# Expert fetches of a decoder layer split into u halves and v halves, with a semaphore for each

## The chip, the cores and the metric

The kernel runs on one core of one Trainium2 chip. The metric is the device time of one execution in microseconds; the median of three runs is quoted, and beside it the time of the one execution that was profiled.

## What is computed

One hybrid decoder layer on 512 tokens of width 1024: token mixing by gated linear attention and stick-breaking attention, a LayerNorm, then PEER channel mixing, then another LayerNorm. Nearly all bytes belong to PEER. For each token and each of 8 heads the best 16 of 16384 experts are chosen, so 128 experts a token; each expert has a u row and a v row of 1024 floats:

```
for a block of 128 tokens (xb), with chosen experts ib and softmax gates gb:
    u = expert_u[ib]
    h = gelu(einsum('tkd,td->tk', u, xb))
    v = expert_v[ib]
    out = einsum('tk,tkd->td', gb * h, v)
```

## The kernel before, in words

The tokens stand in four blocks of 128, one token per partition. A block has 128 slots (8 heads x 16 experts); slot number m runs from 0 to 511 over the four blocks. The table `experts` in HBM has 16384 rows of 2048 floats, a row's u in its first half and its v in the second. For one slot the kernel gathers one row for each of the 128 tokens, 128 rows of 8 KB (1 MB), into one of eight places of the ring buffer (`rows`, `RING = 8`, line 381).

What is done with a slot:

- GpSimd (POOL) issues the gather (line 592) into place `s = m % 8`. Before it, it waits until the slot eight before has been used up: until its matmuls are done (`v_done`, line 590), or, for slots that VectorE adds, until its add is done (`add_done`, line 588). At every sixteenth slot it also waits for the routing of that head (`routed`, line 582). The gather increments `landed[s]` by 16 when all of it is there.
- VectorE takes the dot product of the u half with the token's x1 (`dot`, lines 1325 to 1332), two slots to a step, after waiting for `landed[s]` (line 1329). The product overwrites the u half.
- ScalarE applies gelu to the two dots (line 1085), scales them by the gates (line 1089) and, for slots that TensorE sums, builds a diagonal matrix of the weights (line 1095).
- TensorE multiplies the diagonal with the v half, in 2 matmuls in the code (line 847, `values`), and accumulates in PSUM over the block; 412 of the 512 slots go this way. The other 100 are summed by VectorE (line 1344, `add`), as `is_added` says.

The order of all work is one list written by the program, `PLAN` (`make_plan`, lines 279 to 313), which TensorE, ScalarE, VectorE and SyncE each walk for their own steps. A tick of it holds the dots of two slots, then the routing and attention steps that were put at this tick, then `weigh`, `values` and the `add` of the tick before:

```
plan.append(("dots", g))
plan += wins[b][0][t]
plan += [("weigh", g), ("values", g)]
if g:
    plan.append(("add", g - 1))
```

POOL walks the slots in order, independent of the list. The queues of SyncE load the weights (`w_in`, `w_out`, `w_query`), which share the DMA engines with the gathers. In the first 139 us the projections and the first block's attention are computed, and the ring holds weights; in the first two blocks' ticks the attention of the later blocks is worked in, and in the first three the routing of the block that follows.

Of the kernel before, what the change touches and what calls it, by code (L numbers as in the profile page):

```python
# [12 lines left out]
D = 1024  # L13
# [15 lines left out]
RING = 8  # L29
# [17 lines left out]
def is_added(b, i):  # L47

    if b == 0 and i < SHARED:
        return i % 2 == 1  # L50
    if b == 1 and 24 <= i < SHARED_1:
        return i % 8 in (1, 4, 6)
    return 24 <= i < SLOTS - 8 and i % 8 in ADDED[b]
# [271 lines left out]
def hybrid_layer(nc, x, xT, w_in, w_gate, b_gate, gains, w_out, ln, w_query, keysT, experts, out):  # L325
    ctx = ExitStack()
    with ctx:
        def sb(name, shape, dt=F32):
            return ctx.enter_context(nc.sbuf_tensor(name, shape, dt))

        def sem(name):
            return ctx.enter_context(nc.semaphore(name))
# [37 lines left out]
        idx = sb("idx", [P, 2 * SLOTS], U32)  # L370
# [10 lines left out]
        rows = [ring[:, i * 2 * D:(i + 1) * 2 * D] for i in range(RING)]  # L381
# [31 lines left out]
        def wT(n):  # L413
# [46 lines left out]
            sem(n) for n in ("x1T_done", "x1T_copied", "q_done", "q_copied", "qT_done", "qT_copied", "sc_done",  # L460
                             "sc_copied", "best_ready", "gexp", "routed"))
        landed = [sem(f"landed{i}") for i in range(RING)]
        dot_done, wt_done, diag_done, v_done, add_done, acc_made, ffn_done, var2, rstd2, y_ready, stored = (
            sem(n) for n in ("dot_done", "wt_done", "diag_done", "v_done", "add_done", "acc_made", "ffn_done", "var2",
                             "rstd2", "y_ready", "stored"))
# [87 lines left out]
        @block.gpsimd  # L553
        def _(pool):
            g = nc.gpsimd
            st = Steps(pool, pool_steps)
            g.memset(ident[:], 0.0)
            g.memset(neg_one[:], -1.0)
            g.memset(neg_tri[:], -1.0)
            g.memset(neg_mask[:], 0.0)  # L560
            g.memset(chunk_mask[:], 1.0)
            g.memset(carry, 1.0)
            st(g.iota(iota16[:], [[1, TOPK]], base=0, channel_multiplier=0, allow_small_or_imprecise_dtypes=True))
            st.wait()
            g.affine_select(out=ident[:], in_=ident[:], compare_op=ALU.not_equal, fill=1.0, base=0,
                            pattern=[[-1, P]], channel_multiplier=1)
            g.affine_select(out=neg_tri[:], in_=neg_tri[:], compare_op=ALU.is_ge, fill=0.0, base=0,
                            pattern=[[-1, P]], channel_multiplier=1)
            g.affine_select(out=neg_mask[:], in_=neg_mask[:], compare_op=ALU.is_gt, fill=MASKED, base=0,
                            pattern=[[1, P]], channel_multiplier=-1)  # L570
            g.memset(carry.rearrange("p (c t) -> p c t", t=GC)[:, :, 0:1], 0.0)
            st(g.affine_select(out=chunk_mask[:], in_=chunk_mask[:], compare_op=ALU.is_ge, fill=0.0, base=0,
                               pattern=[[1, P]], channel_multiplier=-1))
            st.wait()
            g.affine_select(out=chunk_mask[:, GC:P], in_=chunk_mask[:, GC:P], compare_op=ALU.is_ge, fill=0.0, base=-GC,
                            pattern=[[0, GC]], channel_multiplier=1).then_inc(made, 1)

            free = {0: TILE_AT["vs", 0], 2: TILE_AT["vg", NB - 1], 4: TILE_AT["gg", 0], 6: TILE_AT["vg", NB - 1]}
            for n in range(NB * SLOTS):
                b, i, s = n // SLOTS, n % SLOTS, n % RING  # L580
                if i % TOPK == 0:
                    pool.wait_ge(routed, n // TOPK + 1)
                if n in free:
                    pool.wait_ge(proj_done, free[n] + 1)
                if n >= RING:
                    m = n - RING
                    if is_added(m // SLOTS, m % SLOTS):
                        pool.wait_ge(add_done, ADDS[m])
                    else:
                        pool.wait_ge(v_done, VALS[m])  # L590
                col = (b % 2) * SLOTS + i
                g.indirect_dma_start(rows[s], None, experts, bass.IndirectOffsetOnAxis(  # L592
                    ap=idx[:, col:col + 1], axis=0)).then_inc(landed[s], 16)

        @block.tensor
        def _(pe):
# [54 lines left out]
            def decay(_):  # L651
                pe.wait_ge(ev_done, TILE_AT["a", 0] + 1)
                for hp in range(2):
                    t.matmul(bank[7 - hp][:], wg[:, hp * P:(hp + 1) * P], aT, start=True, stop=True).then_inc(u_ready, 1)

            def turn_keys(_):
                pe.wait_ge(qk_ready, 1)
                pe.wait_ge(made, 1)
                pe.wait_ge(u_abs, 2)
                for b in range(NB):  # L660
                    for hp in range(2):
                        n = 2 * b + hp
                        mm = t.transpose(bank[6 + n // 4][:, (n % 4) * P:(n % 4 + 1) * P],
                                         kgT[:, hp, b * P:(b + 1) * P], ident[:])
                        if n % 4 == 3:
                            mm.then_inc(kst_T, 1)
# [167 lines left out]
            def values(g):  # L834
                b, i0 = g // TICKS, g % TICKS * GROUP
                if b and i0 == 0:
                    pe.wait_ge(ffn_done, b)
                if not b and i0 == 0:
                    pe.wait_ge(ev_done, len(TILES))
                for i in range(i0, i0 + GROUP):  # L840
                    if is_added(b, i):
                        continue
                    m = b * SLOTS + i
                    s = m % RING
                    pe.wait_ge(diag_done, VALS[m])
                    for n in range(2):
                        mm = t.matmul(bank[n][:], diag[:, s, :], rows[s][:, D + n * 512:D + (n + 1) * 512],  # L847
                                      start=VALS[m] == (VALS[b * SLOTS - 1] if b else 0) + 1, stop=i == SLOTS - 1,
                                      skip_group_check=True)
                    mm.then_inc(v_done, 1)  # L850
# [40 lines left out]
        def _(act):  # L891
# [48 lines left out]
            def decay_log(_):  # L940
                act.wait_ge(bg_in, 16)
                exp_and_log()
                for hp in range(2):
                    act.wait_ge(u_ready, hp + 1)
                    a.activation(ecum[:, hp, :], bank[7 - hp][:], ACT.Abs, bias=bg[:, hp:hp + 1]).then_inc(u_abs, 1)  # L945
                act.wait_ge(u_abs, 2)
                st(a.activation(ecum, ecum, ACT.Exp, scale=-1.0))
                st.wait()
                a.activation(ecum, ecum, ACT.Ln, bias=1.0).then_inc(decay_logged, 1)
# [190 lines left out]
        def _(dve):  # L1140
# [193 lines left out]
            def add(g):  # L1334
                b, i0 = g // TICKS, g % TICKS * GROUP
                for i in range(i0, i0 + GROUP):
                    if is_added(b, i):
                        m = b * SLOTS + i
                        s = m % RING
                        dve.wait_ge(wt_done, g + 1)  # L1340
                        dve.wait_ge(acc_made, b + 1)
                        if ADDS[m] > 1:
                            dve.wait_ge(add_done, ADDS[m] - 1)
                        v.scalar_tensor_tensor(out=acc[:], in0=rows[s][:, D:2 * D], scalar=wts[:, s:s + 1], in1=acc[:],  # L1344
                                               op0=ALU.mult, op1=ALU.add).then_inc(add_done, 1)
# [95 lines left out]
```

## Time and profile before

| | us |
|---|---|
| median of three runs | 1578.4 |
| lowest and highest run | 1577.1, 1583.98 |
| profiled execution | 1572.79 |
| its span, first to last instruction | 1570.8 |

Shares of the span in which the engines are busy: TensorE matmuls 82%, VectorE 71%, GpSimd 39%, ScalarE 37%. The granted clock of TensorE is 0.95 in the mean. HBM is read with 386 GB/s over the span. A row of the instruction groups shows: line, engine, operation, what is written from what, shape, count, then busy time and mean ns of one, then the idle time of the engine just before it and what ended it.

### The profile page before, as it was taken

Reading aid. Unit: us, or ns where it says so; the run is one execution under the profiler, and the core shown is the slowest. Engines: PE = TensorE matmul, PEld = TensorE weight load, DVE = VectorE, ACT = ScalarE, POOL = GpSimd, SP = SyncE. Lnnn points to the kernel's source line nnn. Section 1 sums busy time; section 2 is a strip of 40 time slices with the busy share of each in tenths; the row PEclk is TensorE's granted clock in tenths of the full one; section 3 lists DMA queues with packets and bytes.
Section 4 is the critical chain, followed back from the end, with each engine's and each line's share of the span. In section 5 each row is a group of like instructions: output and inputs, shape, how many; then the busy total and the mean of one; then the engine's idle time right before and its main releaser. Section 6 shows DMA issues by size and latency. Waiting matters only on the chain.

```text
span 1570.8 us, 12378 instructions
## 1 busy us (share of the span) xinstructions
PE 1289.1 (82%) x3588; PEld 625.1 (40%) x3588; DVE 1112.8 (71%) x2460; ACT 587.1 (37%) x1604; POOL 610.9 (39%) x529
## 2 busy tenths in 40 slices
PE   8997999979789899789676888778876777777775
PEld 3454455444345444444343344444422332232222
DVE  0226778967788777887897776787888866767644
ACT  0322323464456355443243333333333433333322
POOL 0001333445344344443344443444455354444440
PEclk9998999999899999999889999999989899999998
DMA  8446999999999999999999999999999999999995
GB/s 287 170 168 246 393 399 398 408 418 414 415 410 412 414 420 401 402 408 409 405 383 419 416 416 416 411 413 383 411 422 421 398 420 421 423 421 421 422 421 214
DMA packets 118900, 607.50 MB, mean 387 GB/s; under 512 B 11681, under 2 KB 37297, under 8 KB 53169
## 3 DMA queue, kind: packets, MB, share of 16 engines
q0 software_dynamic: 73728, 536.90, 83.1%
q1 hardware_dynamic: 45104, 69.82, 12.5%
q8 instruction: 28, 0.46, 0.1%
q14 instruction: 40, 0.32, 0.1%
HBM read 604.59 MB, written 2.10 MB: 386 GB/s over the span
## 4 chain that ended last, share of the span: by engine, by line
PE 41%; DMA 39%; DVE 9%; issue 5%; ACT 4%; POOL 2%; DVEq 0%; SPq 0%; POOLq 0%; ACTq 0%
DMA ring<-in_experts_dram,idx 38%; PE bank L847 18%; PE bank L815 5%; PE bank L617 4%; DVE ring L1331 3%; PE bank L646 3%; PE bank L787 2%; POOL ring L592 2%; PE bank L614 2%; PE bank L648 2%; DVE acc L1344 2%; DMA wst<-in_w_query_dram 2%; ACT small L1089 1%; ACT diag L1095 1%; PE bank L693 1%
## 5 line engine op out<-in xcount | busy, mean ns | idle before, releaser
L847 PE MATMUL bank<-ring,diag 128*128 128x512 f32 x1648 | 814.0, 638 | 232.2 <-ACT diag L1095 222.9
L592 POOL DMA_INDIRECT ring<-in_experts_dram,idx x512 | 608.0, 1187 | 929.7 <-PE bank L847 556.5
L847 PEld LDWEIGHTS bank<-ring,diag 128*128 128x128 f32 x1648 | 315.2, 201 | 662.9 <-ACT diag L1095 332.4
L1331 DVE CUSTOM_DVE_ANT_0 ring<-ring,linear_sb 128x1024 f32<-128x1024 f32 x256 | 309.8, 1222 | 167.1 <-DMA ring<-in_experts_dram,idx 166.0
L1331 DVE CUSTOM_DVE_ANT_0 ring<-ring,x_first 128x1024 f32<-128x1024 f32 x256 | 308.0, 1221 | 124.7 <-DMA ring<-in_experts_dram,idx 123.5
L1085 ACT ACTIVATE small<-small 128x2 f32<-128x2 f32 x256 | 52.1, 203 | 651.7 <-DVE small L1331 651.2
L1095 ACT ACTIVATE diag<-ident,small 128x128 f32<-128x128 f32 x412 | 148.4, 396 | 8.4
L1344 DVE SCALAR_TENSOR_TENSOR acc<-ring,small,acc 128x1024 f32<-128x1024 f32 x100 | 127.8, 1278 | 5.1 <-DVE small L1321 5.0
L1089 ACT ACTIVATE small<-small 128x1 f32<-128x1 f32 x512 | 122.8, 287 | 8.4
L900 ACT ACT_TABLE_LOAD x52 | 66.7, 1283 | 88.7 <-DVE small L1293 32.5
L815 PE MATMUL bank<-wst,x1T 128*128 128x256 f32 x384 | 89.1, 386 | 0.7 <-DMA wst<-in_w_query_dram 0.7
L815 PEld LDWEIGHTS bank<-wst,x1T 128*128 128x128 f32 x384 | 74.2, 194 | 20.6 <-issue 11.0
L1085 ACT ACT_TABLE_LOAD x51 | 65.4, 1283 | 0.9
L617 PE MATMUL bank<-ring 128*128 128x512 f32 x112 | 50.2, 595 | 0.0
L1331 DVE DVE_READ_ACCUMULATOR2_ANT small<- 128x1 f32 x512 | 42.0, 82 | 0.0
L1148 DVE TENSOR_SCALAR ln<-bank,bg 128x512 f32<-128x512 f32 x2 | 1.4, 747 | 52.5 <-ACT acc L945 52.5
L787 PE MATMUL bank<-wst,ogT 128*128 128x512 f32 x80 | 36.0, 593 | 0.0
L1275 DVE MAX8 small<-rt 128x8 f32<-128x128 f32 (+1 forms) x96 | 32.6, 339 | 3.3
L614 PE MATMUL bank<-ring,wst 128*128 128x512 f32 x64 | 29.3, 621 | 6.4 <-DMA wst<-in_w_in_dram 6.4
L617 PEld LDWEIGHTS bank<-ring 128*128 128x128 f32 x112 | 20.6, 190 | 24.7 <-issue 24.7
L815 PE MATMUL bank<-wst,stick_sb 128*128 128x256 f32 x128 | 28.9, 379 | 0.0
L1270 DVE MAX8 small<-rt 128x8 f32<-128x128 f32 (+1 forms) x80 | 27.5, 344 | 1.2
(181 smaller groups left out, 1008.0 us busy)
## 6 DMA issues: line engine op xcount, KB each, us to landing
wst<-in_w_query_dram SPq DMA_DIRECT2D x24, 1024.0 KB, 24.0
wst<-in_w_out_dram SPq DMA_DIRECT2D x12, 1024.0 KB, 11.0
ring<-in_w_in_dram SPq DMA_DIRECT2D x4, 2048.0 KB, 10.4
wst<-in_w_in_dram SPq DMA_DIRECT2D x8, 1024.0 KB, 13.6
ring<-in_experts_dram,idx POOLq DMA_INDIRECT x512, 12.1
ring<-in_xT_dram SPq DMA_DIRECT2D x4, 512.0 KB, 7.0
wst<-in_w_in_dram SPq DMA_DIRECT2D x4, 512.0 KB, 7.8
wst<-in_w_in_dram SPq DMA_DIRECT2D x1, 2048.0 KB, 9.2
```

The costliest lines, as they stand in the source:

```text
L592: g.indirect_dma_start(rows[s], None, experts, bass.IndirectOffsetOnAxis(ap=idx[:, col:col + 1], axis=0)).then_inc(landed[s], 16)
L614: mm = t.matmul(bk[:], w_buf[g][:, k, j * P:(j + 1) * P], xT_sb[:, k, :], start=k == 0, stop=k == KC - 1)
L617: mm = t.matmul(bk[:], xT_sb[:, k, j * P:(j + 1) * P], w_buf[g][:, k, :], start=k == 0, stop=k == KC - 1)
L787: mm = t.matmul(bank[MIX_BANKS[m][half]][:], oT, wo[:, k, half * 512:(half + 1) * 512], start=q == MIX_ORDER[b][0] and k == 0, stop=q == M ...
L815: mm = t.matmul(bank[ROUTE_BANK][:, i * QW:(i + 1) * QW], x1T_of[m][:, k, :], wq[:, k, :], start=k == 0, stop=k == KC - 1)
L847: mm = t.matmul(bank[n][:], diag[:, s, :], rows[s][:, D + n * 512:D + (n + 1) * 512], start=VALS[m] == (VALS[b * SLOTS - 1] if b else 0) + ...
L900: act.preload_act_table_set("natural_log_exp_and_others")
L1085: st(a.activation(acts[:, s0:s0 + GROUP], dots[:, s0:s0 + GROUP], ACT.Gelu))
L1089: ins = a.activation(wts[:, s:s + 1], acts[:, s:s + 1], ACT.Copy, scale=gates[:, col:col + 1])
L1095: a.activation(diag[:, s, :], ident[:], ACT.Copy, scale=wts[:, s:s + 1]).then_inc(diag_done, 1)
L1331: ins = v.tensor_tensor_reduce(u, u, x_sb[b], 1.0, 0.0, ALU.mult, ALU.add, dots[:, s:s + 1])
L1344: v.scalar_tensor_tensor(out=acc[:], in0=rows[s][:, D:2 * D], scalar=wts[:, s:s + 1], in1=acc[:], op0=ALU.mult, op1=ALU.add).then_inc(add_ ...
```

## The change

Each gather of 128 rows of 2048 floats becomes two gathers of 128 rows of 1024 floats from the same indices: first the u halves into the first half of the place, then the v halves into the second, at an offset of 1024 elements. The u gather increments `landed[s]`, the v gather a new semaphore `landed_v[s]`. Both follow one wait for the place. The dots wait for `landed[s]` as before. Waits for `landed_v[s]` are added before the matmuls of a slot on TensorE and before the adds on VectorE.

```diff
         landed = [sem(f"landed{i}") for i in range(RING)]
+        landed_v = [sem(f"landed_v{i}") for i in range(RING)]
...
                 col = (b % 2) * SLOTS + i
-                g.indirect_dma_start(rows[s], None, experts, bass.IndirectOffsetOnAxis(
-                    ap=idx[:, col:col + 1], axis=0)).then_inc(landed[s], 16)
+                for half, done in ((0, landed), (1, landed_v)):
+                    g.indirect_dma_start(rows[s][:, half * D:(half + 1) * D], None, experts, bass.IndirectOffsetOnAxis(
+                        ap=idx[:, col:col + 1], axis=0), element_offset=half * D).then_inc(done[s], 16)
...
                     s = m % RING
+                    pe.wait_ge(landed_v[s], 16 * (m // RING + 1))
                     pe.wait_ge(diag_done, VALS[m])
...
                         dve.wait_ge(wt_done, g + 1)
+                        dve.wait_ge(landed_v[s], 16 * (m // RING + 1))
                         dve.wait_ge(acc_made, b + 1)
```

## Rows read from the trace of the kernel before

**Rows 1.** The page: busy time of each engine, DMA share and rate in 40 slices.
```profile
PE 1289.1 (82%) x3588; PEld 625.1 (40%) x3588; DVE 1112.8 (71%) x2460; ACT 587.1 (37%) x1604; POOL 610.9 (39%) x529
...
DMA  8446999999999999999999999999999999999995
GB/s 287 170 168 246 393 399 398 408 418 414 415 410 412 414 420 401 402 408 409 405 383 419 416 416 416 411 413 383 411 422 421 398 420 421 423 421 421 422 421 214
```

**Rows 2.** Three stretches: length and busy us of each engine, clock, DMA.
```profile
core 0: us, PE busy (x) PEld busy (x) DVE busy (x) ACT busy (x) POOL busy (x), PEclk, DMA share, GB/s
150.00:300.00 150.00, 146.99 (x477) 78.90 (x474) 122.28 (x255) 52.58 (x144) 56.33 (x45) 0.98 1.01 400
300.00:900.00 600.00, 500.35 (x1490) 255.42 (x1489) 468.60 (x1016) 270.89 (x700) 254.95 (x210) 0.94 1.01 410
900.00:1541.00 641.00, 491.54 (x1165) 219.20 (x1163) 467.99 (x1066) 223.05 (x681) 288.57 (x250) 0.94 1.01 415
```

**Rows 3.** DMA queues from 1300 to 1400 us: packets, MB, share of 16 engines.
```profile
q0 software_dynamic: 5782, 42.13, 101.3%
```

**Rows 4.** The page: the chain that ended last, shares by engine and line.
```profile
PE 41%; DMA 39%; DVE 9%; issue 5%; ACT 4%; POOL 2%; DVEq 0%; SPq 0%; POOLq 0%; ACTq 0%
DMA ring<-in_experts_dram,idx 38%; PE bank L847 18%; PE bank L815 5%; PE bank L617 4%; DVE ring L1331 3%; PE bank L646 3%; PE bank L787 2%; POOL ring L592 2%; PE bank L614 2%; PE bank L648 2%; DVE acc L1344 2%; DMA wst<-in_w_query_dram 2%; ACT small L1089 1%; ACT diag L1095 1%; PE bank L693 1%
```

**Rows 5.** The gathers: their group on the page, then line 592 by itself.
```profile
L592 POOL DMA_INDIRECT ring<-in_experts_dram,idx x512 | 608.0, 1187 | 929.7 <-PE bank L847 556.5
...
L592 POOL DMA_INDIRECT ring<-in_experts_dram,idx x512: 932/939/1986, 139.4 to 1540.5; - x171
  PE bank L847: 556.5, 297
  DVE acc L1344: 180.5, 64
DMA to landing us min/median/max: 5.8/12.1/21.3
```

**Rows 6.** Timeline of POOL, 140 to 149 us: first and last of seven.
```profile
140.77 0.94 POOL L592 DMA_INDIRECT ring<-in_experts_dram,idx  x1 [0.30 <-issue]
...
148.22 0.94 POOL L592 DMA_INDIRECT ring<-in_experts_dram,idx  x1 [0.31 <-issue]
```

**Rows 7.** Timelines of POOL and VectorE from 1357 us: start, length, instruction.
```profile
1357.86 1.35 POOL L592 DMA_INDIRECT ring<-in_experts_dram,idx  x1 [2.33 <-PE bank L847]
1359.57 0.94 POOL L592 DMA_INDIRECT ring<-in_experts_dram,idx  x1 [0.36 <-PE bank L847]
...
1357.18 1.22 DVE L1331 CUSTOM_DVE_ANT_0 ring<-ring,linear_sb 128x1024 f32<-128x1024 f32 x1
...
1358.32 1.22 DVE L1331 CUSTOM_DVE_ANT_0 ring<-ring,linear_sb 128x1024 f32<-128x1024 f32 x1
```

**Rows 8.** The gathers of line 592 alone in the three stretches: POOL busy us.
```profile
150.00:300.00 150.00, 56.33 (x45) 0.98 1.01 400
300.00:900.00 600.00, 254.95 (x210) 0.94 1.01 410
900.00:1541.00 641.00, 288.57 (x250) 0.94 1.01 415
```

**Rows 9.** DMA queues from 1565 to 1571 us, the last store of the output.
```profile
q1 hardware_dynamic: 144, 0.52, 21.5%
```

**Rows 10.** Line 1331, the dots: min/median/max ns, first and last start, waits.
```profile
L1331 DVE CUSTOM_DVE_ANT_0 ring<-ring,linear_sb x256: 1203/1224/1274, 535.6 to 1553.9; 128x1024 f32<-128x1024 f32 x128
...
  DMA ring<-in_experts_dram,idx: 289.5, 237
```

**Rows 11.** The page: groups between a dot and its matmuls on ScalarE.
```profile
L1085 ACT ACTIVATE small<-small 128x2 f32<-128x2 f32 x256 | 52.1, 203 | 651.7 <-DVE small L1331 651.2
L1095 ACT ACTIVATE diag<-ident,small 128x128 f32<-128x128 f32 x412 | 148.4, 396 | 8.4
...
L1089 ACT ACTIVATE small<-small 128x1 f32<-128x1 f32 x512 | 122.8, 287 | 8.4
```

**Rows 12.** The page: the queue of the gathers, packets, MB, share of 16 engines.
```profile
q0 software_dynamic: 73728, 536.90, 83.1%
```

## The prediction, made before the change was run

> **What bounds the kernel now.** I began with the page's busy line and its slices [rows 1]: no engine is full, TensorE is busy for 82% of the span and POOL for 39%, but the DMA engines show a 9 in nearly every slice from the fourth on, at some 400 to 420 GB/s. Then I cut the span at 300 and 900 us, where the load of TensorE changes [rows 2]. From 150 to 300 us TensorE is busy for 147.0 of 150 us and 45 fetches are issued, one per 3.33 us. From 300 to 900 us there are 210, one per 2.86 us. From 900 to 1541 us there are 250, one per 2.56 us, and there the DMA engines move 415 GB/s. A quiet stretch shows what a fetch costs them: between 1300 and 1400 us, 5782 packets fill 101.3% of 16 engines x 100 us, so 280 ns a packet, and 9 packets per engine (8 rows and a completion) make 2.52 us per fetch [rows 3]. So the last stage runs at the pace of the DMA engines (2.52 of 2.56 us). The chain that ended last says it too: 38% of the span are expert fetches, the rest mostly TensorE [rows 4].
>
> The second thing to read is the issuer, POOL. It issues 512 gathers of 1187 ns on the mean, and between them it waits 556.5 us for TensorE and 180.5 us for VectorE to free a slot [rows 5]. Those idle times are harmless now; the question is how much of them a second gather per slot leaves.
>
> **What the change removes, adds and moves.** The bytes stay the same, and both halves of a slot are still issued after the same wait for the slot (line 590 or 588), so no transfer is requested earlier. What changes:
>
> 1. *512 gathers more on POOL.* Seven gathers early on stand back to back with nothing to wait for: 0.94 us each and 0.30 us before the next, a pitch of 1.24 us [rows 6]. The 0.30 us are there although every second one of them has no wait in the code, so the second half of a slot pays them too. A gather is one instruction for 128 rows, whatever the length of a row, so I charge a half as a whole. The mean of 1187 ns is above 0.94 us, and the reason can be read in one place [rows 7]: a gather starting at 1357.86, while a dot product runs on VectorE from 1357.18 to 1358.40, takes 1.35 us; it ends 0.94 us after a moment that lies 0.13 us before the dot's end. The dot that starts next (1358.32) does not lengthen it, nor does the gather lengthen the dot (1.22 us), and the gather that starts at 1359.57, just after that dot, takes 0.94 us. So a gather that meets a running dot waits for its end first. By stage the mean gather takes 56.33/45 = 1.252, 254.95/210 = 1.214 and 288.57/250 = 1.154 us [rows 8].
>
>  Two gathers per slot at such means, with 0.305 us before each, need 3.11, 3.04 and 2.92 us per slot. Against the present pace: 3.11 below 3.33, so nothing in the first stage (TensorE still sets it); 3.04 against 2.857 x 210 = +38 us; 2.92 against 2.564 x 250 = +89 us. Together **+127 us**. The whole gives the same: 1024 x (1.187 + 0.305) = 1528 us, where the first and last gather start 1401 us apart [rows 5]. POOL becomes the bound from about 300 us on; the ring is then refilled the moment POOL comes round, its waits for TensorE go to nearly nothing.
>
> 2. *Less meeting of dots.* The dots and adds are as many as before but lie in a longer time, so a gather meets fewer. The surplus over 0.939 us, for two gathers a slot, is 2 x 210 x 0.275 = 116 us and 2 x 250 x 0.215 = 108 us; with stages some 5% and 11% longer it falls by 6 + 12 = **-18 us**.
>
> 3. *The DMA engines* get 16 row packets of 4 KB and 2 completions per slot in place of 8 of 8 KB and 1. The nearest row for 4 KB is the last store of the output, 128 rows of 4 KB with 16 completions, in the other direction: 21.5% of 16 x 6 us over 16 engines is 1.29 us a transfer, so 2.58 us per slot instead of 2.52 [rows 9]. 0.06 x 460 slots = +28 us if the DMA engines set the pace; behind POOL at 2.9 us it costs **0**. If that cover goes, it is the price of the first rival.
>
> 4. *Dots wait for the u half alone.* VectorE now waits 289.5 us for fetches [rows 10]. In a short queue a u half lands about 1.25 us earlier than the whole. The dots could start sooner, but a slot freed sooner only waits for POOL: **0** in the middle. At the end it shows. The last gather starts at 1540.5 and the last dot at 1553.9, 13.4 us later, because some four fetches stood queued (median to landing 12.1 us, shortest 5.8 us) [rows 5, 10]. With POOL as the bound the queue is short: the last u lands some 5.8 - 1.25 = 4.5 us after its gather, which is about 3 us after the last v gather. That saves about **-10 us** of the tail.
>
> 5. *New waits.* TensorE waits for the v half before 412 slots' matmuls; behind it stand the other slots and the routing work. VectorE waits in front of 100 adds (line 1344). Between the landing of u and the first use of v lie a dot (1.22 us), the gelu (0.20), two scalings (2 x 0.29) and the diagonal (0.40) [rows 11], 2.4 us; the v half lands one gather pitch (1.24 to 1.5 us) later. So both waits find their semaphore up, **0**. A wait instruction itself costs at most the 0.30 us between two gathers, 412 x 0.3 = 124 us on TensorE, which is idle for 150 of 641 us in the last stage [rows 2]; that is the upper bound and it is hidden; below, nothing.
>
> Sum: 127 - 18 - 10 = +99 us on the profiled execution's 1572.8 us (span 1570.8): 1672. The median of the runs, 1578.4, lies 5.6 us above the profiled execution, so **1677 us** as a median. The bounds of the term that carries it: with every gather at 1.24 us (no dot met) POOL needs 2.49 us a slot, under the DMA engines, and the first term vanishes; with every gather at the first stage's 1.252 us, POOL needs 3.11 us throughout and the term is 53 + 137 = +190 us. I take the stage means, because the dots go on throughout, at any phase. The forecast's own range is 1630 to 1715.
>
> **A rule weighed.** The gather's row says 0.94 + 0.30 us of POOL per gather, whatever follows. The Trainium skill, "DMA: Bandwidth & Descriptors", section on the anatomy of one DMA on the gpsimd path, calls descriptor generation a small part of a fixed cost that is mostly completion latency. By that rule the second gather would cost POOL little, and the sum would be the first rival's.
>
> **Rivals.**
> *The DMA engines stay the bound.* If gathers interleave with the dots so that few meet one (a POOL pitch under 2.56 us per slot, so a mean gather under 0.98 us), the first term goes and the packets' +28 us remain: 1601 profiled, 1606 as a median. For it: in the first gathers the pitch is 1.24 us. Against: in no stage is the mean under 1.15 us. Chance 0.12.
> *A half gather costs half.* On the other side: if a gather's time followed its bytes, POOL would need no more than now and the earlier dots would count. The decisive point is a gather of 0.6 us. The gain is bounded by what the DMA engines are short of 422 GB/s: 400, 410 and 415 GB/s in the three stages [rows 2] make 8 + 17 + 11 = 36 us; less 28 us for the packets, -8 us: 1570. For it: no row shows a gather of shorter rows. Against: the 144 packets per gather stay [rows 12], 73728 over 512. Chance 0.05. The Trainium skill, "Perfetto Trace Analysis", section on DMA optimizations, says that splitting may let work start sooner where the DMA engines are generally idle; here their rows show them at 1.01 of their time.
> *More dots are met.* If u landings, which now follow POOL's own rhythm, put a dot in the way of each gather, it is 3.11 us per slot everywhere: +190 - 10 us, 1758. For it: a dot that starts at a landing is tied to a gather's start. Against: the thinning of point 2. Chance 0.13.
>
> **How the numbers follow.** Forecast 0.70, rivals 0.12, 0.05 and 0.13. The range 1605 to 1735 takes in the first rival and the lower part of the third; it leaves out the second and the most of the third. About 0.5% (8 us) can be told from no change here. Faster by more: half of the second rival, 0.03; within it: 0.03; slower: 0.94.
>
> **What would show it.** Right: 1024 gathers on the issuing line with a mean of 1.1 to 1.2 us and a POOL busy for about 70% of the span (with its 0.30 us gaps nearly full after 300 us); the gaps before gathers put down to "issue" and not to TensorE; DMA share near 0.9 in the late slices and about 365 GB/s; landings of some 5 to 6 us. First rival: DMA share still 1.01 with 4 KB packets of 160 to 165 ns. Second: gathers of 0.6 us. Third: gathers of 1.25 us or more in the last stage. It is wrong if POOL still waits for TensorE for hundreds of microseconds.

## The result, and the profile after

The changed kernel takes 1666.4 us (median; 1661.5 to 1668.5) where the kernel before takes 1577.8 us in the same comparison. The ratio is 1.0553, 95% interval 1.0525 to 1.0581: slower by 5.5%, about 89 us. The profiled execution took 1664.59 us with a span of 1662.5 us, 91.7 us more than the span before.

The page of the changed kernel, first the busy line, the slices of POOL and of the DMA engines, then the chain that ended last and the group of the gathers (they stand on line 594 now):

```profile
PE 1335.1 (80%) x3588; PEld 644.2 (39%) x3588; DVE 1119.0 (67%) x2460; ACT 586.2 (35%) x1604; POOL 1157.4 (70%) x1041
...
POOL 0004777767887777777778778777777777777773
...
DMA  8556999999999999999999999999999999999995
GB/s 281 184 170 259 386 390 395 405 406 404 396 379 379 406 409 389 372 392 397 372 369 353 405 407 352 407 366 383 356 375 373 378 393 380 383 403 388 371 385 220
...
POOL 33%; PE 30%; DMA 17%; issue 12%; DVE 4%; ACT 3%; POOLq 0%; DVEq 0%; SPq 0%; ACTq 0%
POOL ring L594 33%; DMA ring<-in_experts_dram,idx 16%; PE bank L850 12%; PE bank L619 3%; PE bank L817 3%; PE bank L650 3%; PE bank L616 2%; PE bank L648 2%; DVE ring L1334 1%; ACT small L1092 1%; PE bank L789 1%; PE bank L709 1%; ACT diag L1098 1%; PE bank L695 1%; PE bank L724 1%
...
L594 POOL DMA_INDIRECT ring<-in_experts_dram,idx x1024 | 1154.6, 1127 | 481.6 <-issue 288.2
```

POOL was 2% of the chain [rows 4] and is 33% now, with most of the 12% "issue" its own gaps between gathers. A busy share of 70% looks like room. It is not, as line 594 by itself shows, first the idle times before a gather and their number, then the landings:

```profile
L594 POOL DMA_INDIRECT ring<-in_experts_dram,idx x1024: 932/940/1994, 140.7 to 1639.0; - x171
...
  issue: 288.2, 945
...
  PE bank L850: 44.0, 70
  DVE acc L1348: 12.6, 8
...
DMA to landing us min/median/max: 5.1/6.9/15.3
```

945 of 1024 gathers start 0.3 us after the one before, with nothing to wait for. The waits for TensorE and VectorE, 556.5 and 180.5 us before [rows 5], are 44.0 and 12.6 us, and part of those is the same 0.3 us. From the first to the last gather it takes 1498.3 us instead of 1401.1; gathers of 1127 ns and gaps of about 0.305 us make up 1467 of them, 1024 x 1.432.

The gathers alone by stage (busy time of POOL and their number, to be held against [rows 8]):

```profile
150.00:300.00 150.00, 112.67 (x94) 0.97 1.02 393
300.00:900.00 600.00, 461.04 (x395) 0.92 1.01 388
900.00:1541.00 641.00, 496.34 (x459) 0.90 1.00 384
```

Two gathers are a slot, so 47, 197.5 and 229.5 slots: one per 3.19, 3.04 and 2.79 us, where it was 3.33, 2.86 and 2.56. The first stage did not get slower, the last lost most. The first number behind the counts is TensorE's granted clock, a mean over stretches at its two levels (1.2 and 2.4 GHz); in the last stage it is 0.90, where it was 0.94, with TensorE busy for 475.54 us of the stage, where it was 491.54 [rows 2]. The lower clock does not set the pace: over the whole span the gathers wait for TensorE 44.0 us, gaps of 0.3 us included. And the mechanism by which gathers meet dots, in the timeline of POOL and VectorE:

```profile
1360.22 1.49 POOL L594 DMA_INDIRECT ring<-in_experts_dram,idx  x1 [0.30 <-issue]
...
1362.01 0.94 POOL L594 DMA_INDIRECT ring<-in_experts_dram,idx  x1 [0.30 <-issue]
...
1362.43 1.23 DVE L1334 CUSTOM_DVE_ANT_0 ring<-ring,linear_sb 128x1024 f32<-128x1024 f32 x1 [1.53 <-DMA ring<-in_experts_dram,idx]
1363.25 1.21 POOL L594 DMA_INDIRECT ring<-in_experts_dram,idx  x1 [0.30 <-issue]
...
1364.77 0.94 POOL L594 DMA_INDIRECT ring<-in_experts_dram,idx  x1 [0.30 <-issue]
```

The dot waits for its u half, starts at 1362.43 and runs to 1363.66. The gather that was issued at 1363.25 is held until shortly before that end and takes 1.21 us; the next takes 0.94 us again. The gather that started at 1362.01 was running when the dot began, and neither is longer for it: 0.94 and 1.23 us. Idle time of VectorE ahead of its dots is no room here: POOL feeds it.

### The profile page after: what moved, and what is told of

Read it like the earlier page. It is cut to its first block, busy times and chain, and to the rows that moved or that the text cites. A ratio compares the mean times of both kernels' runs of the same rounds, so it can differ in the third digit from the quotient of the medians.

```text
span 1662.5 us, 13397 instructions
## 1 busy us (share of the span) xinstructions
PE 1335.1 (80%) x3588; PEld 644.2 (39%) x3588; DVE 1119.0 (67%) x2460; ACT 586.2 (35%) x1604; POOL 1157.4 (70%) x1041
## 4 chain that ended last, share of the span: by engine, by line
POOL 33%; PE 30%; DMA 17%; issue 12%; DVE 4%; ACT 3%; POOLq 0%; DVEq 0%; SPq 0%; ACTq 0%
POOL ring L594 33%; DMA ring<-in_experts_dram,idx 16%; PE bank L850 12%; PE bank L619 3%; PE bank L817 3%; PE bank L650 3%; PE bank L616 2%; PE bank L648 2%; DVE ring L1334 1%; ACT small L1092 1%; PE bank L789 1%; PE bank L709 1%; ACT diag L1098 1%; PE bank L695 1%; PE bank L724 1%
## 5 line engine op out<-in xcount | busy, mean ns | idle before, releaser
L594 POOL DMA_INDIRECT ring<-in_experts_dram,idx x1024 | 1154.6, 1127 | 481.6 <-issue 288.2
L850 PE MATMUL bank<-ring,diag 128*128 128x512 f32 x1648 | 853.2, 664 | 285.4 <-ACT diag L1098 275.5
L850 PEld LDWEIGHTS bank<-ring,diag 128*128 128x128 f32 x1648 | 329.7, 210 | 737.6 <-issue 716.0
```

The costliest lines, as they stand in the source:

```text
L594: g.indirect_dma_start(rows[s][:, half * D:(half + 1) * D], None, experts, bass.IndirectOffsetOnAxis(ap=idx[:, col:col + 1], axis=0), elem ...
```

## The experiments

My theory: POOL's issuing sets the pace (two gathers a slot, each about 0.94 us plus 0.3 us, more when a dot is running). The rival had become stronger by the profile after: the DMA engines still show a 9 in every slice at some 380 GB/s, so 4 KB packets might simply be slow, and POOL's row only its consequence.

**Fewer bytes, as many gathers.**

```diff
-                for half, done in ((0, landed), (1, landed_v)):
-                    g.indirect_dma_start(rows[s][:, half * D:(half + 1) * D], None, experts, ...
+                for half, done, width in ((0, landed, D), (1, landed_v, 256)):
+                    g.indirect_dma_start(rows[s][:, half * D:half * D + width], None, experts, ...
```

Expected:

> The changed kernel, but the second gather of a slot fetches only the first 256 of the 1024 floats of each v row (the rest of v is left as it lies in the ring). Still 1024 gathers with as many packets, 5/8 of the bytes. If POOL's issuing sets the pace (theory 1): POOL still needs 2 x (1.13 + 0.31) = 2.87 us per slot from the ninth slot on, so 1640 to 1670 us, with the DMA engines half idle. If the DMA engines set it because 4 KB packets are slower than they look (theory 2, 2.7 us of packets per slot at a share of 1.00): the packets of a slot fall to about 1.75 us and the time falls to that of TensorE and POOL's waits, under 1560 us.

Measured: 1696.6 us, one time. With 5/8 of the expert bytes the kernel is no faster, it is slower, so the DMA engines do not set the pace. The page, DMA slices and rate, then the group of the gathers:

```profile
DMA  8546788979877876788777877776777767677774
GB/s 284 186 152 227 251 271 278 321 240 326 270 231 245 280 250 221 240 290 285 222 244 258 269 241 242 228 221 216 221 218 229 234 200 222 212 229 236 224 224 152
...
L594 POOL DMA_INDIRECT ring<-in_experts_dram,idx x1024 | 1211.8, 1183 | 460.1 <-issue 287.4
```

The time is above my range as well. The gathers went from 1127 to 1183 ns, 57 us over 1024 of them, more than the 30 us by which this time lies above the changed kernel's. Its timeline shows why:

```profile
1363.06 0.94 POOL L594 DMA_INDIRECT ring<-in_experts_dram,idx  x1 [0.31 <-issue]
1363.91 1.23 DVE L1334 CUSTOM_DVE_ANT_0 ring<-ring,linear_sb 128x1024 f32<-128x1024 f32 x1 [1.97 <-DMA ring<-in_experts_dram,idx]
1364.31 1.65 POOL L594 DMA_INDIRECT ring<-in_experts_dram,idx  x1 [0.30 <-issue]
...
1366.27 0.95 POOL L594 DMA_INDIRECT ring<-in_experts_dram,idx  x1 [0.31 <-issue]
...
1367.16 1.23 DVE L1334 CUSTOM_DVE_ANT_0 ring<-ring,linear_sb 128x1024 f32<-128x1024 f32 x1 [2.01 <-DMA ring<-in_experts_dram,idx]
1367.52 1.69 POOL L594 DMA_INDIRECT ring<-in_experts_dram,idx  x1 [0.30 <-issue]
```

The queue is shorter (a landing takes 4.5 us in the median, where it took 6.9), and in both slots shown the dot starts 0.4 us ahead of a later second gather and holds it for 0.7 us. Such stretches are not the rule: with every second gather held like that, the mean would be (0.94 + 1.65)/2 = 1.30 us and not 1.183. This is the mechanism of my third rival.

**A second gather of 64 bytes a row, the 8 KB fetch left whole.** The edit is shown against the kernel before; `spare` is a small buffer that nobody reads, and the waits for `landed_v` are those of the changed kernel.

```diff
                 g.indirect_dma_start(rows[s], None, experts, bass.IndirectOffsetOnAxis(
                     ap=idx[:, col:col + 1], axis=0)).then_inc(landed[s], 16)
+                g.indirect_dma_start(spare[:, s, :], None, experts, bass.IndirectOffsetOnAxis(
+                    ap=idx[:, col:col + 1], axis=0)).then_inc(landed_v[s], 16)
```

Expected:

> The kernel before with its 8 KB gather whole, and after each a second gather of 64 bytes a row into a spare buffer; dots wait for the whole fetch. Theory 1 (a gather costs POOL the same whatever it carries): POOL needs as much as in the changed kernel, 1650 to 1685 us, second gathers of 1.1 to 1.2 us. Theory 2 (DMA packets): 8 x 11 + 9 ns, some 0.1 us of packets more in a slot of 2.52 us, so at most 1578 + 45 = 1623 us. If a gather's time followed its bytes, the second would take well under 0.6 us and the time would stay under 1600.

Measured: 1651.0 us, ratio 1.0447 (1.0407 to 1.0488). The groups of the two gathers:

```profile
L594 POOL DMA_INDIRECT ring<-in_experts_dram,idx x512 | 576.2, 1125 | 325.6 <-DVEq L1328 136.2
L596 POOL DMA_INDIRECT spare<-in_experts_dram,idx x512 | 569.0, 1111 | 156.2 <-issue 155.3
```

64 bytes a row cost POOL 1111 ns, 8 KB a row 1125. A gather's time does not follow its bytes, and the second gather by itself, with the rows still fetched in packets of 8 KB, brings some 72 of the 89 us. That disposes of the rival of the half gather at half price.

**The second gather with 16 rows instead of 128.** The edit is shown against the kernel with the second gather of 64 bytes a row.

```diff
-                g.indirect_dma_start(spare[:, s, :], None, experts, bass.IndirectOffsetOnAxis(
-                    ap=idx[:, col:col + 1], axis=0)).then_inc(landed_v[s], 16)
+                g.indirect_dma_start(spare[0:16, s, :], None, experts, bass.IndirectOffsetOnAxis(
+                    ap=idx[0:16, col:col + 1], axis=0)).then_inc(landed_v[s], 16)
```

Expected:

> As the kernel with a second gather of 64 bytes a row, but the second gather takes 16 rows instead of 128. If POOL's time is for the instruction: gathers of 0.94 us and more again, 1635 to 1665 us. If it is for the rows: the second gather takes 0.12 us plus a fixed part and the time falls below 1610 us, towards 1580.

Measured: 1628.5 us, ratio 1.0324 (1.0261 to 1.0387), a little below the range for "the instruction" and far above that for "the rows". Line 596 and line 594 by themselves, min/median/max ns:

```profile
L596 POOL DMA_INDIRECT spare<-in_experts_dram,idx x512: 842/880/1897, 141.3 to 1606.0; - x171
```
```profile
L594 POOL DMA_INDIRECT ring<-in_experts_dram,idx x512: 945/952/1999, 139.9 to 1604.7; - x171
```

An eighth of the rows saves some 70 ns in the median. Nearly all of a gather's time on POOL is for the instruction.

**Dots that hinder no gather, split and unsplit.**

```diff
-                    ins = v.tensor_tensor_reduce(u, u, x_sb[b], 1.0, 0.0, ALU.mult, ALU.add, dots[:, s:s + 1])
+                    ins = v.tensor_reduce(dots[:, s:s + 1], u, AX_X, ALU.add)
```

Expected of the split kernel with this edit, and of the kernel before with it:

> The changed kernel with each dot product replaced by a sum over the u row (one operand in SBUF instead of two; the product with x1 is left out), about as long on VectorE. Theory 1 with its second part (a gather waits for the end of a running two-operand instruction): dots hinder no gather any more, a gather takes 0.95 to 1.0 us, POOL needs 2.5 to 2.6 us per slot, and the DMA engines at 2.58 us per slot set the pace again: 1590 to 1620 us. If the 0.19 us above 0.94 have nothing to do with the dots, or the DMA engines set the pace: 1655 to 1675 us.

> The kernel before with the same replacement of dots by sums over the u row. POOL has 637 us of idle time there, so shorter gathers (0.95 to 1.0 us) should give nothing: 1570 to 1582 us by both theories. Under 1560 us it would say that the dots cost something else than POOL's time, and the comparison of the split kernel with and without dots would be off by that.

Measured: split 1601.1 us, ratio 1.0135 (1.0093 to 1.0176); whole 1572.6 us, 0.9959 (0.9942 to 0.9976). The split kernel's page and a piece of its timeline:

```profile
L594 POOL DMA_INDIRECT ring<-in_experts_dram,idx x1024 | 1003.5, 980 | 564.9 <-issue 280.9
L1334 DVE TENSOR_REDUCE small<-ring 128x1 f32<-128x1024 f32 x512 | 613.9, 1214 | 323.5 <-DMA ring<-in_experts_dram,idx 322.0
```
```profile
1358.05 1.22 DVE L1334 TENSOR_REDUCE small<-ring 128x1 f32<-128x1024 f32 x1 [1.34 <-DMA ring<-in_experts_dram,idx]
1358.36 0.94 POOL L594 DMA_INDIRECT ring<-in_experts_dram,idx  x1 [0.30 <-issue]
```

A gather issued 0.3 us into a sum of the same 1.22 us takes 0.94 us. The sum differs from the dot in two things: it reads one operand instead of two, and it writes no product. Two other instructions of the same run tell these apart:

```profile
361.17 0.68 DVE L1195 SCALAR_TENSOR_TENSOR sp_sb<-bank,sp_sb 128x512 f32<-128x512 f32 x1
361.35 0.94 POOL L594 DMA_INDIRECT ring<-in_experts_dram,idx  x1 [0.30 <-issue]
...
1047.61 1.28 DVE L1348 SCALAR_TENSOR_TENSOR acc<-ring,small,acc 128x1024 f32<-128x1024 f32 x1
1048.27 1.44 POOL L594 DMA_INDIRECT ring<-in_experts_dram,idx  x1 [0.31 <-issue]
```

The first writes 512 numbers a partition into SBUF, but one of its two operands lies in PSUM (`bank`); a gather issued 0.18 us into it is not held. The second, the add of a slot, has two operands in SBUF and holds a gather to 0.12 us before its end. So it is two operands in SBUF that hold a gather up, and about two thirds of what the gathers still lose here, above 0.94 us each, is lost behind the adds. Two gathers need 2 x (0.980 + 0.305) = 2.57 us a slot, and the split kernel falls by 65 us to where POOL no longer sets the pace alone: its waits for TensorE and for the adds are back (102.9 and 45.4 us), and in the stage from 900 us the DMA engines move 406 GB/s. What it still loses against the unsplit kernel with sums, 28.5 us, is an upper bound of the price of the smaller packets.

**Every second slot split.**

```diff
+                if s % 2 == 0:
+                    g.indirect_dma_start(rows[s], None, experts, bass.IndirectOffsetOnAxis(
+                        ap=idx[:, col:col + 1], axis=0)).then_inc(landed[s], 16)
+                    continue
                 for half, done in ((0, landed), (1, landed_v)):
...
```

The waits for `landed_v` stand before the split slots alone. Expected:

> Only every second slot is fetched in two halves: 768 gathers. If POOL's pace is the cause (a threshold): three gathers per two slots need 3 x (1.15 + 0.305) = 4.4 us, the DMA engines 2.52 + 2.58 = 5.1 us, so POOL stays hidden and only the packets of 256 slots count, +14 us at most: 1575 to 1600 us. If each further gather costs its share (a sum): half of the loss, 1610 to 1630 us.

Measured: 1585.3 us, ratio 1.0041 (1.0023 to 1.0059). It is a threshold and no sum: half of the further gathers cost 6 us, the other half over 80. The waits of POOL in it show that it again waits for slots (line 594 fetches whole slots, line 598 halves):

```profile
POOL ring L594 <- PE bank L855: 204.9, 130, 8.1
...
POOL ring L598 <- DVE acc L1354: 85.9, 37, 7.0
POOL ring L598 <- PE bank L855: 58.2, 92, 1.9
```

**Dots that wait for both halves.**

```diff
                     dve.wait_ge(landed[s], 16 * (m // RING + 1))
+                    dve.wait_ge(landed_v[s], 16 * (m // RING + 1))
```

Expected:

> The changed kernel with the dots made to wait for both halves again, so that nothing starts earlier than before. If the early dots are worth nothing while POOL sets the pace: 1655 to 1685 us, the same as the changed kernel (1666) within 1%. If they were hiding part of a larger loss, over 1690. A third possibility: a dot that starts at the landing of u lies in the way of a later gather, and moving it by one gather's pitch changes how many gathers meet one; then the mean gather changes from 1.13 us and the time by 1.02 us for each ns of it.

Measured: 1685.1 us, ratio 1.0663 (1.0618 to 1.0707), against 1.0553 (1.0525 to 1.0581) for the changed kernel: the early dots are worth some 19 us by the medians, 17 by the ratios. Line 594 in it:

```profile
L594 POOL DMA_INDIRECT ring<-in_experts_dram,idx x1024 | 1171.3, 1144 | 487.2 <-issue 288.4
```
```profile
L594 POOL DMA_INDIRECT ring<-in_experts_dram,idx x1024: 932/940/1994, 139.0 to 1661.2; - x171
```

The mean gather is 16 ns longer, 17 us over 1024. That is the third possibility of the expectation: moving the dots changes how much the gathers lose behind them. The last gather starts 23.4 us before the end of the span (1684.6 us), as in the changed kernel (23.5 us), so the early dots gain nothing in the tail, the time after the last gather.

**Further waits alone.**

```diff
+                    pe.wait_ge(landed[s], 16 * (m // RING + 1))
                     pe.wait_ge(diag_done, VALS[m])
...
                         dve.wait_ge(wt_done, g + 1)
+                        dve.wait_ge(landed[s], 16 * (m // RING + 1))
```

Expected:

> The kernel before with nothing but further waits: TensorE before the matmuls of a slot and VectorE before an add wait once more for the whole fetch, which the dots have already seen. All theories put these at nothing: 1570 to 1586 us. Over 1595 would mean that the new waits were a part of the loss.

Measured: 1578.6 us, ratio 0.9998 (0.998 to 1.0015). A wait whose semaphore is up costs nothing here. Whether the v half is there in time is another question, which point 5 below takes up.

## Why the prediction was right, and where its steps were off

Forecast 1677 us in a range of 1605 to 1735; measured 1666.4. The mechanism, POOL as the new bound, is shown by fewer bytes not helping, by a second gather without bytes doing nearly the same harm, and by the threshold at every second slot. By steps:

1. *The second gathers.* Forecast with the dots' thinning of point 2: 127 - 18 = +109 us for the train of gathers. Measured from first to last gather: 1498.3 - 1401.1 = +97. The term that was mis-sized is the time that gathers lose behind VectorE's instructions. Above 0.939 us a gather they lost 1154.6 - 1024 x 0.939 = 193 us, where 2 x (608.0 - 512 x 0.939) - 18 = 236 was forecast: a gather took 1.199, 1.167 and 1.081 us in the three stages, where I had carried over 1.252, 1.214 and 1.154. On the other side POOL kept some 33 us of real waits that I had put at nearly nothing. The two misses, -43 and +33 us, nearly cancel, so the closeness of the sum is in part luck. The middle stage shows it: 3.04 us a slot came out as forecast, as 2 x (1.167 + 0.305) = 2.94 us of gathers and some 0.1 us of waits. The last stage came out below (2.79 for 2.92, or 2.87 with the thinning). The first, left to TensorE at 3.33 us, took 3.19; POOL hardly waits there either, so it took over earlier than "from about 300 us on":

```profile
L594 POOL DMA_INDIRECT ring<-in_experts_dram,idx x101: 933/940/1982, 140.7 to 298.5; - x101
...
  issue: 27.7, 91
  PE bank L850: 11.7, 9
```

 That gathers wait for a running dot is shown by the sums, which remove it: 1127 to 980 ns.

2. *The carried mean* was weaker than I said. "The dots go on throughout, at any phase" failed: with POOL as the bound the dots start at landings, which follow POOL's own gathers, and the mean gather changes with when they come, 1127 ns in the changed kernel, 1144 with later dots, 1183 with shorter transfers. My third rival named this; in the change itself it did not reach 1.25 us.

3. *The DMA engines.* The packets' price, 28 us where they set the pace, agrees with the 28.5 us between the two kernels with sums, though those are an upper bound, and the first rival's 1606 us with the 1601 us measured where dots hinder nothing. But three signs that I gave were wrong: the DMA share stayed at 1.00 in the late slices (forecast 0.9), the engines moved 384 GB/s (forecast 365; the pitch was shorter), and landings took 6.9 us and not 5 to 6.

4. *Early dots.* The tail shrank from 30.3 to 23.5 us, 6.8 us for a forecast of 10. The step gave it to the early u and the short queue; the kernel whose dots wait for both halves has the same tail, so it is the short queue alone. "0 in the middle" was wrong: they are worth 17 to 19 us there, nearly all of it by where they put the dots among the gathers.

5. *New waits:* nothing, as forecast. Behind `landed_v` there is hardly a wait to see: before its matmuls TensorE waits for the diagonal, and the adds wait 6.8 us in all.

```profile
L850 PE MATMUL bank<-ring,diag 128*128 128x512 f32 x1648 | 853.2, 664 | 285.4 <-ACT diag L1098 275.5
...
L1348 DVE SCALAR_TENSOR_TENSOR acc<-ring,small,acc 128x1024 f32<-128x1024 f32 x100 | 127.9, 1279 | 6.8 <-DVE small L1324 6.3
```

The Trainium skill's rule weighed before ("DMA: Bandwidth & Descriptors", anatomy of one DMA) that descriptor generation is a small part does not fit a kernel that issues this often: 1111 ns of POOL for 64 bytes a row. The Trainium skill, "Perfetto Trace Analysis", section "What "DMA-bound" means", names the issuing engine beside the DMA engines as a thing that can bind, its track solid with DMA slices. The trace agrees on what binds: 945 gathers of 1024 start 0.3 us after the last. With these gaps between the gathers, POOL's track is busy for 70% of the span and not solid.

## What to carry to other kernels

Count an indirect gather as an instruction of its issuer, whatever it carries, add the gap before the next, and divide the idle time of the issuer by that before splitting anything: here some 637 us of idle (1401 us from first to last gather, less 608 of gathers and 512 gaps of 0.3) held half of the second gathers for 6 us and not the rest. Read a queue that is issued by an engine by the waits before its instructions, not by the engine's busy share: POOL was the bound at 70%. And when the bound moves to the issuer, the timing of what disturbs it, here VectorE's dots, becomes a term of the sum.

## What the runs showed of the hardware that I had not expected

- The busy share of the DMA engines does not tell whether they are the bound. It was 1.00 at 384 GB/s behind POOL and 1.01 at 415 GB/s as the bound. With 5/8 of the expert bytes it showed 0.73 at 228 GB/s in the stage from 900 us, where the rate of before would make 0.55. Half of its 4 KB packets took 159 ns or less, as in the changed kernel, but their mean was 202 ns, where it was 168; what stretched some of them is not shown.
- A gather of 16 rows takes POOL 880 ns in the median, one of 128 rows 952 ns in the same kernel.
- A gather waits for a running VectorE instruction with two operands in SBUF, not for a sum over one. The Trainium skill, "SBUF — State Buffer", section "SBUF: two separate sides", tells of a port pair shared by VectorE and GpSimd that a VectorE instruction with two SBUF inputs locks against a GpSimd instruction that reads SBUF; a gather reads its indices there, and the trace agrees. The same sentence says that whichever starts first has it for the whole instruction. The trace differs there: the dot that starts while a gather is running still takes 1.22 us [rows 7]. And in the split kernel with sums an add that started 0.09 us ahead of a gather was itself the one to take longer, 1.35 us where the median is 1.28; the gather took 0.93.
